# Layer 0's mixer gate: four modulation weight tiles behind z's first tiles, and the sums of x's squares between the tiles that stay

### What does this kernel compute?

```python
def rmsnorm(x, w):
    xf = x.astype(jnp.float32)
    xf = xf * lax.rsqrt(jnp.mean(xf * xf, axis=-1, keepdims=True) + EPS)
    return xf.astype(x.dtype) * w

def ada_modulation(cond, w, b):
    m = jax.nn.silu(cond) @ w + b
    return jnp.split(m[:, None, :], 6, axis=-1)

    for i in range(DEPTH):
        sm_p, cm_p, gm_p, sf_p, cf_p, gf_p = ada_modulation(c_ctx[None], ada_w[i], ada_b[i])
...
        hp = rmsnorm(xp, norm_mix_w[i]) * (1.0 + cm_p) + sm_p
...
            op, hf, hb = ssd_mixer(hp, 1, zeros_state, zeros_state, *prm)
...
        xp = xp + gm_p * op
        hp = rmsnorm(xp, norm_mlp_w[i]) * (1.0 + cf_p) + sf_p
        xp = xp + gf_p * sq_relu_mlp(hp, mlp_w1[i], mlp_w2[i])
```

### What does the change do?

In layer 0 tiles 8 to 11 of the modulation leave the start of the program. In the order of the ring they come behind z's first three tiles and dt's, and TensorE multiplies them after z(5), once VectorE has taken the last sums of dt out of PM[1]; VectorE adds their bias between the tables and the transposes of the scan. The sums of x's squares move from behind the last of the twelve tiles to behind the fourth of the eight that stay; only the end of the second range stays behind the eighth. The first operation on the modulation covers the eight tiles.

```diff
--- before.py
+++ after.py
@@ -379,6 +379,9 @@
                 fetch(w_dt[j, 0], 512)
                 z(1)
                 z(2)
+                if i == 0:
+                    for pc in range(8, 12):
+                        ada(0, pc)
                 for g in range(4):
                     for pc in range(2):
                         fetch(w_in[j, 8 + 2 * g + pc])
@@ -412,7 +415,7 @@
                             ada(0, 12 + q)
                     out(ot)
 
-            for pc in range(12):
+            for pc in range(8):
                 if pc == 2:
 
                     for k in (2, 3):
@@ -466,7 +469,7 @@
                     ot = pc * 2 + o
                     for k in range(8):
                         ins = mm(ada_bank(i, half)[:, ot * 2:ot * 2 + 2], wv[:, k, o * 128:(o + 1) * 128], scond[:, k, :],
-                                 pq == 0 and o == 0 and k == 0, pq == 11 and o == 1 and k == 7)
+                                 (pq == 0 or i == 0 and pc == 8) and o == 0 and k == 0, pq == 11 and o == 1 and k == 7)
                 ins.then_inc(S["ada_mm"], tick("ada_mm", i, pc))
                 release(n, "ada_mm", i, pc)
 
@@ -668,6 +671,11 @@
                     mm(outv, ones_b, dAh[:, :, d * 32:(d + 1) * 32], True, False)
                     mm(outv, ones_b, dAl[:, :, d * 32:(d + 1) * 32], False, True).then_inc(S["cum"], tick("cum", j, d, 1))
                 z(5)
+                if i == 0:
+
+                    pe.wait_ge(S["cumv"], at("cumv", j, 1))
+                    for pc in range(8, 12):
+                        ada(0, pc)
 
                 def heads():
 
@@ -898,12 +906,16 @@
 
             pe.wait_ge(S["ld_cb"], 16)
             pe.wait_ge(S["scond"], 1)
-            for pc in range(12):
+
+            for pc in range(8):
                 ada(0, pc)
-            for r in range(2):
-                for k in range(7):
-                    sums(0, k, r)
-                sums_end(0, r)
+                if pc == 3:
+                    for r in range(2):
+                        for k in range(7):
+                            sums(0, k, r)
+                        if r == 0:
+                            sums_end(0, 0)
+            sums_end(0, 1)
             for i in range(4):
                 (ssd if i % 2 == 0 else fnet)(i)
                 mlp(i)
@@ -1230,13 +1242,18 @@
             def tt(out, in0, in1, op):
                 return dve.tensor_tensor(out=out, in0=in0, in1=in1, op=op)
 
+            def ada_out(i, c0, c1):
+
+                dve.wait_ge(S["ada_mm"], at("ada_mm", i, c1 // 2 - 1))
+                bias = sm[:, i * SM_LAYER + c0:i * SM_LAYER + c1]
+                return tt(mods[i % 2][:, c0:c1, :], ada_bank(i, c0 // 24)[:, 2 * c0:2 * c1].rearrange("p (m u) -> p m u", u=2),
+                          bias.unsqueeze(2).to_broadcast([128, c1 - c0, 2]), ALU.add)
+
             def ada(i, half):
                 mb = mods[i % 2]
                 c0 = half * 24
-                dve.wait_ge(S["ada_mm"], at("ada_mm", i, 12 * half + 11))
-                bias = sm[:, i * SM_LAYER + c0:i * SM_LAYER + c0 + 24]
-                tt(mb[:, c0:c0 + 24, :], ada_bank(i, half)[:, 2 * c0:2 * c0 + 48].rearrange("p (m u) -> p m u", u=2),
-                   bias.unsqueeze(2).to_broadcast([128, 24, 2]), ALU.add).then_inc(S["mods"], tick("mods", i, half, "raw"))
+
+                ada_out(i, c0, 16 if i == half == 0 else c0 + 24).then_inc(S["mods"], tick("mods", i, half, "raw"))
                 dve.wait_ge(S["mods"], at("mods", i, half, "raw"))
                 n0 = i * SM_LAYER + 48 + 8 * half
                 nw = sm[:, n0:n0 + 8]
@@ -1369,6 +1386,8 @@
                     for d in range(2):
                         ins = tt(dv[:, 1, d], src[:, d], dv[:, 0, d], ALU.subtract)
                     ins.then_inc(S["tabv"], tick("tabv", j, "hl%d" % w))
+                if i == 0:
+                    ada_out(0, 16, 24).then_inc(S["mods"], tick("mods", 0, 0, "gate"))
                 for w, dst in ((0, cshlT), (1, nuhlT)):
                     for b, (c0, n4) in enumerate(QUADS):
                         dve.wait_ge(S["hl_tr"], at("hl_tr", j, w, b))
```

### What did one profiled run look like?

How to read it: one execution, slowest core, us unless ns; L and a number is a source line. 1 busy time by engine, 2 the same in 40 slices (tenths; PEclk the granted TensorE clock), 3 DMA queues, 4 the chain that set the end, 5 groups by cost and what they waited for, 6 DMA issues and landing times.

```text
span 2925.9 us, 45972 instructions; the slowest of 8 cores (2910.7 to 2925.9 us)
## 1 busy us (share of the span) xinstructions
PE 2521.5 (86%) x17006; PEld 1350.7 (46%) x17006; DVE 1177.9 (40%) x1716; ACT 1048.9 (36%) x1437; POOL 408.8 (14%) x542
## 2 busy tenths in 40 slices
PE   1877888888999979799997778888889998879998
PEld 1444444444455534355553444444445554335554
DVE  0455288852431041432035544887443203133302
ACT  2645455540421041522044455555332203143201
POOL 1000444301011000011100014442001110000000
PEclk9899999998999999999999999999999999989999
DMA  9222311117466430266732223111136654013332
GB/s 197 41 37 45 71 52 62 55 45 124 76 118 118 88 90 4 46 118 116 152 76 40 37 44 91 59 55 48 40 56 118 118 110 104 1 29 57 60 62 90
DMA packets 69046, 215.96 MB, mean 74 GB/s; under 512 B 7776, under 2 KB 10208, under 8 KB 68832
## 3 DMA queue, kind: packets, MB, share of 16 engines
q0 software_dynamic: 42912, 151.28, 30.1%
q1 hardware_dynamic: 25920, 61.74, 6.1%
HBM read 332.78 MB, written 31.46 MB: 124 GB/s over the span
## 4 chain that ended last, share of the span: by engine, by line
PE 74%; issue 8%; DVE 8%; ACT 6%; DMA 3%; DVEq 0%; ACTq 0%; POOL 0%; SPq 0%; POOLq 0%
PE pa L443 69%; PE pm L443 6%; DVE arena L1231 4%; DVE arena L1228 2%; ACT arena L915 2%; ACT arena L1164 2%; ACT arena L942 1%; DMA arena<-ada_w 1%; DMA arena<-ssd_w_out 1%; DVE arena L1308 1%; DMA arena<-xT 1%; ACT arena L924 1%; DVE arena L1469 0%; ACT arena L934 0%; ACT arena L931 0%
## 5 line engine op out<-in xcount | busy, mean ns | idle before, releaser
L443 PE MATMUL pa<-arena 128*128 128x512 bf16 (+4 forms) x14354 | 2339.7, 322 | 151.0 <-DVE arena L1231 93.7
L443 PEld LDWEIGHTS pa<-arena 128*128 128x128 bf16 (+2 forms) x14354 | 1231.6, 100 | 1225.2 <-issue 379.1
L1231 DVE TENSOR_TENSOR arena<-arena 128x512 bf16<-128x512 bf16 (+5 forms) x568 | 415.6, 741 | 517.4 <-ACT arena L971 373.4
L1228 DVE SCALAR_TENSOR_TENSOR arena<-pa,arena 128x1279 f32<-128x1279 f32 (+3 forms) x164 | 203.6, 1256 | 635.2 <-PE pa L443 481.2
L443 PE MATMUL pm<-arena 128*128 128x2 bf16 (+3 forms) x2652 | 249.6, 218 | 242.7 <-ACT arena L915 113.5
L924 ACT ACTIVATE arena<-arena 128x1280 bf16<-128x1280 f32 (+1 forms) x90 | 95.0, 1055 | 662.0 <-DVE arena L1228 653.2
L971 ACT ACTIVATE arena<-pa 128x1280 f32<-128x1280 f32 x128 | 158.1, 1238 | 395.1 <-PE pa L443 395.1
L443 PEld LDWEIGHTS pm<-arena 128*128 128x128 bf16 x2652 | 130.4, 98 | 339.1 <-issue 304.4
L1164 ACT ACTIVATE arena<-pa 128x512 bf16<-128x512 f32 x320 | 191.1, 599 | 247.8 <-PE pa L443 232.6
L1231 DVE TENSOR_TENSOR arena<-pa,arena 128x512 bf16<-128x512 f32 (+3 forms) x308 | 196.8, 639 | 125.1 <-PE pa L443 124.7
L1228 DVE SCALAR_TENSOR_TENSOR arena<-arena 128x512 f32<-128x512 f32 (+4 forms) x294 | 183.6, 688 | 124.2 <-ACT arena L934 55.7
(11 more groups left out here) (42 smaller groups left out, 328.1 us busy)
## 6 DMA issues: line engine op xcount, KB each, us to landing
arena<-mlp_w POOLq DMA_DIRECT2D x128, 512.0 KB, 8.3
arena<-ada_w POOLq DMA_DIRECT2D x96, 512.0 KB, 6.8
st_out<-arena SPq DMA_DIRECT2D x80, 256.0 KB, 2.1
arena<-ssd_w_in POOLq DMA_DIRECT2D x32, 512.0 KB, 5.2
arena<-xT SPq DMA_DIRECT2D x16, 640.0 KB, 7.2
arena<-ssd_w_out POOLq DMA_DIRECT2D x16, 512.0 KB, 11.5
arena<-dftA SPq DMA_DIRECT2D x16, 512.0 KB, 8.6
x_spill<-arena SPq DMA_DIRECT2D x8, 640.0 KB, 8.3
```

Source lines behind the costliest of these rows:

```text
L443: return pe.matmul(out, lhsT, rhs, start=start, stop=stop, skip_group_check=True)
L1228: return dve.scalar_tensor_tensor(out=out, in0=in0, scalar=scalar, in1=in1, op0=op0, op1=op1)
L1231: return dve.tensor_tensor(out=out, in0=in0, in1=in1, op=op)
```

### How fast was the old version?

| | before |
|---|---|
| time, median of 3 runs | 2925.69 us (2924.61 to 3062.9) |
| profiled execution, its own time | 2927.76 us |
| its span, slowest core (all eight: 2910.7 to 2925.9) | 2925.9 us |
| TensorE matmul busy | 2521.5 us, 86% |
| VectorE busy | 1177.9 us, 40% |
| ScalarE busy | 1048.9 us, 36% |
| TensorE in the first fortieth of the span (73 us) | one tenth busy |
| chain that ended last, by engine | TensorE 74%, issue 8%, VectorE 8%, ScalarE 6%, DMA 3% |

### What was expected?

The prediction took TensorE's wait for weights to bound the start, with the rest carried by a chain that starts earlier. It summed 2925.7 - 17.9 + 0.3 = 2908 us, range 2899 to 2918.

### Did it help?

The edit saved 0.63% of the run time.

The kernel with the change takes 2910.59 us (median of 7 runs) against 2925.9 us for the kernel before in the same runs. Some runs were disturbed on one half of the chip, so the comparison goes by the undisturbed ones: ratio 0.9937, 95% interval 0.9924 to 0.995. That is 18.4 us less (0.0063 x 2925.9), with an interval of 14.6 to 22.2 us.

What follows compares the result with a forecast made beforehand.

Steps and rivals of the forecast that it cites:

- Tiles: four landings of 3.1 us: At the start: four tiles leave the line, each landing about 3.1 us after the one before, against 0.57 us on TensorE.
- Sums: hidden, without holding up the loads: Start: 15 or 16 sums of 0.43 us fit in waits after the fourth tile, end by 47 us, delay no landing.
- Moved up whole: From first scaling to z(5): everything moves up, scaling starting near 53.0 instead of 70.89 us, 17.9 us less.
- The price behind z(5): Behind z(5): 2.3 us of moved matmuls fit a 2.57 us wait; some 0.3 us comes back.
- VectorE's extra operation: In the chain of transposes behind z(5): costs some 0.3 us.
- the late load of the first projection's weights: Behind z(5): 9.2 us available against 8.4 us to landing, so it just fits or costs a microsecond or two.
- The strongest way to the other side: Behind z(5): moved tiles and first projection tile land late, five waits of 5 us, ending near 2933 us; no separate chance.
- The sum: Whole kernel: 2925.7 - 17.9 + 0.3 = 2908 us.

### Why was the prediction right?

**The main cause.** Before the change, the first scaling of x stood at the end of a line: twelve modulation tiles, from the third on landing 3.1 us apart, then sums of squares and 1/rms for another 5.8 us. The change takes four landings out of that line and lets the sums run between landings. The first scaling starts 18.1 us earlier (median of the cores, 70.19 to 52.09 us), and the kernel is 18.4 us faster (interval 14.6 to 22.2). Of the 18.1 us, 12.7 come from the modulation being ready earlier (its last operation starts at 51.72 instead of 64.43 us in the median) and 5.5 from the shorter way from there to the first scaling. Each part was also made by itself. Moving the tiles alone brought the first scaling 11.9 us forward; hiding the sums alone shortened the way from the modulation to the first scaling from 5.82 to 0.36 us.

**Tiles: four landings of 3.1 us.** The prediction priced a tile by the interval of the landings (3.1 us), not by its matmuls (0.57 us). That was right: with the change TensorE still waited 2.67 us ahead of the eighth tile and worked 0.56 us on it. The loads are a stream at its limit here. Before and after, the DMA engines of the core were busy all the time (share 1.03 to 1.04) and wrote 170 GB/s; that is twice as many bytes read, since they turn float32 into bfloat16. The view by windows (columns: window and its length, then busy us of TensorE, its weight loads, VectorE, ScalarE and GpSimd with their counts, then granted clock, DMA share and GB/s), of the kernel before and of the kernel after:

```profile
38.00:52.00 14.00, 2.60 (x77) 2.41 (x78) 0.00 (x0) 0.00 (x0) 2.11 (x4) 1.00 1.04 171
...
75.00:89.00 14.00, 11.87 (x40) 4.68 (x41) 9.84 (x18) 12.87 (x25) 0.00 (x0) 0.74 0.01 2
```

```profile
38.00:52.00 14.00, 7.12 (x79) 3.77 (x79) 0.00 (x0) 2.68 (x4) 2.11 (x4) 0.84 1.03 170
52.00:57.00 5.00, 0.56 (x16) 0.51 (x16) 3.87 (x8) 2.65 (x5) 0.53 (x1) 0.50 1.10 177
57.00:72.00 15.00, 12.29 (x42) 4.86 (x43) 10.45 (x19) 13.43 (x27) 0.00 (x0) 0.74 0.41 71
```

The Trainium skill, page "DMA: Bandwidth & Descriptors", section "Where 436 GB/s comes from", puts the limit of one core's share of the memory at about 358 GB/s; an estimate by that is 2.9 us for a tile of 1 MiB read. The trace's 3.1 us are 338 GB/s read, close to it; no run here shows which part of the path sets the limit. The loads of x, which stay float32, ran at 342 to 343 GB/s between 17 and 30 us of the kernel before; so a converted tile takes as long here as its float32 bytes take unconverted.

**Sums: hidden, without holding up the loads.** The prediction had the fourth tile done near 40 us and the sums by 47 us; the trace shows 40.4 (39.78 + 0.57) and 45.6 us (43.58 + 1.99). TensorE's busy time from 38 to 52 us rises from 2.60 to 7.12 us while the DMA share stays at 1.03. That the queue holds enough tiles for the sums to delay no landing was right: in the median the modulation was ready at 51.72 us with the sums between the tiles, and at 52.46 us with the same eight tiles and the sums behind the last of them. The reason is in the ring of five slots: the load of the eighth tile goes out when the third is released, at 37.4 us, before the sums begin. Behind the sums TensorE's granted clock was 0.50 (52 to 57 us; the lower of its two levels, 1.2 GHz of 2.4), but the eighth tile's 16 matmuls took 0.56 us there, as they did at 1.00 before (0.57).

**Moved up whole.** From the first scaling on, the two kernels run alike: to the first projection it is 51.58 us before (122.47 - 70.89) and 51.59 us after (105.09 - 53.50) on the slowest core; the medians over the cores are 51.36 and 51.70 us, and the single cores of both kernels lie between 50.7 and 52.0 us. The first pair of z runs at the same mean granted clock, 0.74, in the windows 75 to 89 us before and 57 to 72 us after, so the earlier start is not paid back in clock. The prediction had z's first tile land near 55 us, before its use near 57: it landed at 54.7 us, and z started at 57.72 us. The gain was 18.1 us at the first scaling, 18.0 at the first eviction of the convolution and 18.95 at the end of the span, medians of the cores.

**The price behind z(5).** The prediction counted 0.3 us for VectorE's extra operation. That was too high: the operation takes 0.17 us, and the transposes took 7.29 us with it against 7.20 before. For the late load of the first projection's weights the sum counted nothing, though the prediction left open whether it "just fits, or costs a microsecond or two". It fitted: asked for 9.3 us before its use, it landed after 7.0 us, with 2.3 us to spare. With the four tiles left out altogether, TensorE's way from z(5) to the projection was the same (2.57 + 7.28 against 2.56 + 7.29 us). The strongest way to the other side, that the moved tiles and the projection's tile land late one after another, did not occur: the last moved tile, asked for at 85.35 us, landed after 5.2 us at 90.6 us, 4.5 us before TensorE took the first of them.

**The sum.** The prediction took 17.9 us from the start and 0.3 us back, for 2908 us; measured were 17.4 us on the same core, 18.1 in the median of the cores, and 2910.59 us. The difference of 0.5 us on that core is mostly the eighth tile, which started at 52.16 us there instead of the 51.66 us of the kernel before. The landings scatter by 3 us between cores, so that the sum came this close from one core's rows is in part luck.

### What carries over to other kernels?

Where a start waits on a stream of weights, price a tile by the interval between landings, and put in front only the tiles that the first dependent operation needs. What is taken out should go where the engine waits for another engine anyway, and the rows there must be checked twice: for the wait that takes the work (2.57 us for 1.74 us of matmuls here), and for the ring's next load (9.3 us from issue to use here, of which the landing took 7.0). Work that needs none of the stream belongs into its gaps, since behind the last tile it stands at full length.

### What was not expected of the hardware?

The same loads land up to 3.6 us apart on different cores of one execution (the first scaling of the kernel before starts between 67.38 and 70.95 us). They are that far apart already at the third tile, which TensorE begins between 32.90 and 36.64 us; what sets them apart stays open. Two kernels with the same twelve tiles at the start differed by 1.2 us in the median of the cores. A gain of 5 us at the start is therefore read better from the distance between two instructions of one core than from their absolute times, or from the kernel's time: for the hidden sums alone the time's interval was 0 to 11.7 us, the distance 5.5 us.
